# Stick-breaking attention between its neighbours: gated values, copies by bank and two convolution units moved

### Which function is being tuned?

```python
def gdn_branch(qkv, gate, a, b, conv_w, a_log, dt_bias, norm_w):
    ...
    o = gated_delta_rule(q, k, v, g, beta)
    o = o * lax.rsqrt(jnp.mean(o * o, axis=-1, keepdims=True) + EPS) * norm_w.astype(jnp.float32)
    o = o * jax.nn.silu(gate.astype(jnp.float32).reshape(shp))
    ...

def stick_breaking_branch(qkv):
    ...
        z = jnp.einsum("bqhd,bkhd->bhqk", q[:, q0:k_len], k[:, :k_len]).astype(jnp.float32) * scale
        t_idx = q0 + jnp.arange(Q_BLOCK)
        s_idx = jnp.arange(k_len)
        mask = s_idx[None, :] < t_idx[:, None]
        log_1m = jnp.where(mask, jax.nn.log_sigmoid(-z), 0.0)
        after = lax.cumsum(log_1m, axis=3, reverse=True) - log_1m
        att = jnp.where(mask, jnp.exp(jax.nn.log_sigmoid(z) + after), 0.0)
        outs.append(jnp.einsum("bhqk,bkhd->bqhd", att.astype(v.dtype), v[:, :k_len]))
    ...

def short_conv_branch(xin, gate_b, gate_c, conv_w):
    ...
```

### What was edited?

1. The table load for logarithm and exponential, and the high part of the first value unit come ahead of ScalarE's wait for the last state product.
2. TensorE runs the first value unit, two sums of squares, and then one sum ahead of each other value unit instead of behind it. The gated values' high and low parts (`gdn_value`, `lo_value`) are placed between roots and units, where they were a block after all of them.
3. VectorE's four copies of the value tokens come after all gated values, each waiting for its own bank. TensorE counts the banks.
4. The scores of pair 0 no longer wait for ScalarE's increment of `sb_att` after the gated values; they wait for the fourth root and the token copies.
5. The first two convolution units run in pair 3, in the places that the features have in the other pairs. Their splits (and that of the third) move into the pair too, and VectorE copies the first one out there. Its loop over the other 11 is unrolled.

```diff
 # TensorE, value_tokens, in the loop over banks c
+                    if q == 3 and c < 3:
+                        mm.then_inc(tok_done, 1)
...
                 pe.wait_ge(o_copied, NCH)
+                value_tokens(0)
                 for h in range(GH):
-                    value_tokens(h)
                     if h >= 2:
                         pe.wait_ge(l2_root, h - 1)
                     stats(1, bank=2 + h % 2)
+                    if h:
+                        value_tokens(h)
...
+                def conv_unit(n):
+                    u, t = U0["sc"] + n, T0["sc"] + n
+                    split_ready(u)
+                    bank_free(t)
+                    tile(u, u, 8, ps[:, t % 2, :], H).then_inc(w_used, 1)
...
                 def scores(pair):
-                    pe.wait_ge(sb_att, 8 * pair + 8)
...
-                        pe.wait_ge(sb_att, 8 * pair + (n + 13))
+                        pe.wait_ge(sb_att, 8 * pair + (n + 5))
...
-                    pe.wait_ge(val_full, V0["sb"] + pair - VF["sb"])
                     if pair == 0:
+                        pe.wait_ge(l2_root, GH)
                         pe.wait_ge(sb_v, 4)
+                    else:
+                        pe.wait_ge(sb_att, 8 * pair)
+                        pe.wait_ge(val_full, V0["sb"] + pair - VF["sb"])
                     scores(pair)
-                    if more:
-                        features(pair + 1, 0)
-                    suffixes(pair, 0)
-                    if more:
-                        features(pair + 1, 1)
-                    suffixes(pair, 1)
+                    for hh in range(2):
+                        if more:
+                            features(pair + 1, hh)
+                        else:
+                            conv_unit(hh)
+                        suffixes(pair, hh)
                     outputs(pair)
...
 # GpSimd, end of the delta rule
-                for n in range(1, 6):
+                for n in range(1, 7):
                     lo(U0["sb"] + n, U0["sb"] + n)
-                values("gdn", GH, y_hi[0], y_lo[0])
+                    if n >= 4:
+                        h = n - 4
+                        lo_value(V0["gdn"] + h, V0["gdn"] + h, y_hi[0][:, h, :], y_lo[0][:, h, :])
+                lo_value(V0["gdn"] + 3, V0["gdn"] + 3, y_hi[0][:, 3, :], y_lo[0][:, 3, :])
...
 # GpSimd and ScalarE, in the pairs
-                        if i <= 2 * SB_PAIRS:
+                        if i <= 2 * SB_PAIRS + 2:
...
 # ScalarE, end of the delta rule
+                act.preload_act_table_set(LN_EXP)
+                hi(U0["sb"] + 2, U0["sb"] + 2, 0)
                 act.wait_ge(ws_done, NCH - 1)
...
                 head_norms(all_tiles(o_t, GH), 0, P, (o_copied, NCH),
-                           between=lambda h: hi(U0["sb"] + 2 + h, U0["sb"] + 2 + h, 0))
-                values("gdn", GH, y_hi[0])
+                           between=lambda h: h and hi(U0["sb"] + 2 + h, U0["sb"] + 2 + h, 0),
+                           behind=lambda h: h and gdn_value(h - 1))
+                hi(U0["sb"] + 6, U0["sb"] + 6, 0)
+                gdn_value(2)
+                gdn_value(3)
...
 # ScalarE, start of stick-breaking
-                act.sem_inc(sb_att, 8)
-                act.preload_act_table_set(LN_EXP)
-                hi(u0 + 6, u0 + 6, 0)
...
 # VectorE
             def token_values():
-                dve.wait_ge(*u_done(U0["sb"] + 5))
                 for c in range(4):
+                    dve.wait_ge(*((tok_done, NCH + c + 1) if c < 3 else u_done(U0["sb"] + 5)))
                     dve.tensor_copy(v_all[:, c, :], ps[:, 4 + c, :]).then_inc(sb_v, 1)
...
                     ins.then_inc(l2_done, 1)
-                    if h == 2:
-                        token_values()
...
+                token_values()
...
                         if pair < SB_PAIRS - 1:
                             copy_feature(2 * pair + 2 + n)
+                        elif n:
+                            dve.wait_ge(soft_high, 8 * pair + 4)
+                            dve.wait_ge(soft_low, 8 * pair + 4)
+                            copy_tile(scc[:, 0, :], T0["sc"] % 2, U0["sc"])
...
-                unit_loop(dve, 12, 6, body, chain=link, ops=6, u0=u0)
+                for s in range(1, 12):
+                    body(s, 0)
...
 # the list of stages of TensorE, of GpSimd and of ScalarE
-            for step in (mix, delta_rule, stick_breaking, lambda: plain("sc", 12), merge, wout, ffn1, s5, glu,
+            for step in (mix, delta_rule, stick_breaking, lambda: plain("sc", 12, done=2), merge, wout, ffn1, s5, glu,
...
-                         lambda: value_units("sc", 12, y_hi[2], y_lo[2], per=6, every=3),
+                         lambda: value_units("sc", 12, y_hi[2], y_lo[2], per=6, every=3, ahead=True, held=1),
...
-            for step in (mix, delta_rule, stick_breaking, lambda: value_units("sc", 12, y_hi[2], sc_wait, per=6, every=3),
+            for step in (mix, delta_rule, stick_breaking, lambda: value_units("sc", 12, y_hi[2], sc_wait, per=6, every=3, ahead=True, held=1),
```

More of the change, by code:

```diff
@@ L656, in lead_unit, with plain @@
                     x_square(False)
-            def plain(phase, n, xs=H, v=None, k_units=1, sums=0, lead=0, hold=0, behind=None):
+            def plain(phase, n, xs=H, v=None, k_units=1, sums=0, lead=0, hold=0, behind=None, done=0):
                 u0, t0 = U0[phase], T0[phase]
@@ L693, in plain @@
                 first_tile, at_start = [v is not None], [True]
-                skip = 0
+                skip = done
                 if v is not None or sums:
@@ L1282, in values, with value_units @@
                     lo_value(V0[name] + k, V0[name] + k, hi[:, k, :], low[:, k, :])
-            def value_units(phase, n, hi, low, per=2, every=1, vals=None, ahead=False):
+            def value_units(phase, n, hi, low, per=2, every=1, vals=None, ahead=False, held=0):
                 v0 = V0[vals or phase]
@@ L1293, in body @@
                 def body(s, j):
-                    lo(j * per + (u0 + s + 2), u0 + s + 2)
+                    if s >= held:
+                        lo(j * per + (u0 + s + 2), u0 + s + 2)
                     work(s, j)
@@ L1389, in stick_breaking @@
             def stick_breaking():
-                u0, v0 = U0["sb"], V0["sb"]
-                lo(u0 + 6, u0 + 6)
+                v0 = V0["sb"]
                 for pair in range(SB_PAIRS):
@@ L1438, in next_unit, with units_behind @@
                 hi(U0[phase] + 1, U0[phase] + 1, 0)
-            def units_behind(phase, n, work=None, per=2, ahead=False):
+            def units_behind(phase, n, work=None, per=2, ahead=False, held=0):
                 u0 = U0[phase]
@@ L1445, in body @@
                     u = u0 + s + 2
-                    hi(j * per + u, u, j * per)
+                    if s >= held:
+                        hi(j * per + u, u, j * per)
                     if work:
@@ L1502, in values, with head_norms @@
                     hi_value(v, dst[:, k, :], (val_full, v + 1 - VF[name]))
-            def head_norms(tiles, l0, n, ready=None, between=None):
+            def head_norms(tiles, l0, n, ready=None, between=None, behind=None):
                 def rooted(j):
@@ L1519, in head_norms @@
                         rooted(j - 1)
+                        if behind:
+                            behind(j - 1)
                 rooted(len(tiles) - 1)
@@ L1545, in gate_tile, with value_units @@
                 act.activation(gsil[:, n, :], ps[:, (T0["gate"] + n) % 2, :], ACT.Copy).then_inc(acc_free, 1)
-            def value_units(phase, n, dst, wait, per=2, every=1, ahead=False, behind=None):
+            def value_units(phase, n, dst, wait, per=2, every=1, ahead=False, behind=None, held=0):
                 v0 = V0[phase]
@@ L1555, in work @@
                         behind(s)
-                units_behind(phase, n, work, per=per, ahead=ahead)
+                units_behind(phase, n, work, per=per, ahead=ahead, held=held)
             def mix():
@@ L1632, in delta_rule, with gdn_value @@
                 head_norms(all_tiles(o_t, GH), 0, P, (o_copied, NCH),
-                           between=lambda h: hi(U0["sb"] + 2 + h, U0["sb"] + 2 + h, 0))
-                values("gdn", GH, y_hi[0])
+                           between=lambda h: h and hi(U0["sb"] + 2 + h, U0["sb"] + 2 + h, 0),
[3 more added lines that the diff above has]
+                gdn_value(3)
+            def gdn_value(h):
+                v = V0["gdn"] + h
+                hi_value(v, y_hi[0][:, h, :], (val_full, v + 1 - VF["gdn"]))
             def stick_breaking():
```

### What does the profiler show before the change?

One profiled execution on the slowest core, in us unless ns is written; L12 is line 12 of the kernel. 1 busy time (PEld: TensorE's weight loads), 2 busy tenths in 40 slices (PEclk: granted clock), 3 DMA queues, 4 the chain that ended last, 5 costly groups with the idle time before them and its releaser, 6 DMA issues. The chain is left out here.

```text
span 2359.4 us, 31619 instructions
## 1 busy us (share of the span) xinstructions
PE 2255.2 (96%) x11865; PEld 1737.5 (74%) x11865; DVE 942.2 (40%) x1346; ACT 784.8 (33%) x1213; POOL 974.4 (41%) x505
## 2 busy tenths in 40 slices
PE   6999889999989999998989999999999999999999
PEld 3688668788757788776767788887766457888887
DVE  3475343222237636962453233332245443333300
ACT  4341462222233222222143322222365453222211
POOL 3321454545426534643214455553343003555543
PEclk9999999999999999999999999999998899999999
DMA  3220212333213333533742323332221002332322
GB/s 113 74 83 15 63 37 76 93 98 95 84 61 104 102 113 115 154 114 134 219 148 89 90 95 97 98 99 96 72 90 54 1 1 80 98 98 93 108 95 88
DMA packets 69560, 214.60 MB, mean 91 GB/s; under 512 B 15560, under 2 KB 22600, under 8 KB 67424
## 3 DMA queue, kind: packets, MB, share of 16 engines
q1 hardware_dynamic: 60816, 197.40, 26.4%
q10 hardware_dynamic: 8656, 15.98, 1.9%
HBM read 196.31 MB, written 18.87 MB: 91 GB/s over the span
## 5 line engine op out<-in xcount | busy, mean ns | idle before, releaser
L1257 POOL TENSOR_TENSOR w_lo<-w_raw,w_hi 128x1024 fp32r<-128x1024 f32 (+2 forms) x299 | 763.5, 2554 | 1110.8 <-ACT w_hi L1420 1110.7
L625 PE MATMUL ps<-h_hi,w_hi 128*128 128x512 f32 x1536 | 614.3, 400 | 46.5 <-DVE h_lo L2005 16.5
L1420 ACT ACTIVATE w_hi<-w_raw 128x1024 fp32r<-128x1024 f32 (+2 forms) x299 | 329.8, 1104 | 918.5 <-PE ps L625 880.8
L625 PE MATMUL ps<-h_hi,w_lo 128*128 128x512 f32 x1536 | 601.6, 392 | 0.0
L625 PE MATMUL ps<-h_lo,w_hi 128*128 128x512 f32 x1536 | 601.4, 392 | 0.0
L625 PEld LDWEIGHTS ps<-h_hi,w_hi 128*128 128x128 f32 x1536 | 290.3, 189 | 140.3 <-issue 46.5
L625 PEld LDWEIGHTS ps<-h_hi,w_lo 128*128 128x128 f32 x1536 | 290.3, 189 | 61.7
L625 PEld LDWEIGHTS ps<-h_lo,w_hi 128*128 128x128 f32 x1536 | 290.7, 189 | 60.9 <-issue 3.1
L625 PE MATMUL ps<-e_hi,w_hi 128*128 128x512 f32 x352 | 140.6, 399 | 1.6 <-POOL w_lo L1257 1.6
L625 PE MATMUL ps<-e_hi,w_lo 128*128 128x512 f32 x352 | 140.4, 399 | 0.0
L625 PE MATMUL ps<-e_lo,w_hi 128*128 128x512 f32 x352 | 138.8, 394 | 0.0
(11 more groups left out here) (429 smaller groups left out, 3186.1 us busy)
## 6 DMA issues: line engine op xcount, KB each, us to landing
w_raw<-in_w SPq DMA_DIRECT2D x267, 512.0 KB, 3.6
w_raw<-in_w SPq DMA_DIRECT2D x32, 704.0 KB, 4.2
w_raw<-in_w SPq DMA_DIRECT2D x12, 768.0 KB, 4.4
scratch_l<-stage ACTq DMA_DIRECT2D x16, 256.0 KB, 2.3
scratch_c<-p_buf ACTq DMA_DIRECT2D x8, 512.0 KB, 3.1
l_all<-scratch_l SPq DMA_DIRECT2D x4, 1024.0 KB, 6.2
c_pow<-scratch_c SPq DMA_DIRECT2D x4, 1024.0 KB, 7.3
toep<-scratch_t SPq DMA_DIRECT2D x4, 1024.0 KB, 8.1
```

Of the source, the lines that this page charges most:

```text
L625: mm = pe.matmul(out, w[:, slot, w0 + k, 0:m], o[:, k0 + k, :], start=first and k == 0 and n == 0, stop=last and k == k_n - 1 and n == 2)
L1257: pool.tensor_tensor(w_lo[:, slot, 0:k_n, :], w_raw[:, slot, 0:k_n, :], w_hi[:, slot, 0:k_n, :], ALU.subtract).then_inc(lo_done, 1)
L1420: act.activation(w_hi[:, slot, 0:k_n, :], w_raw[:, slot, 0:k_n, :], ACT.Copy).then_inc(hi_done, 1)
```

### What were the times without the change?

| what | value |
|---|---|
| median of three runs | 2362.03 us (2359.61 to 2363.41) |
| the profiled execution's own time | 2361.22 us |
| its span in the profile | 2359.4 us |
| TensorE (PE) busy | 2255.2 us, 96% |
| GpSimd (POOL) busy | 974.4 us, 41% |
| VectorE (DVE) busy | 942.2 us, 40% |
| ScalarE (ACT) busy | 784.8 us, 33% |
| mean granted TensorE clock | 0.98 |

### What was predicted before the run?

TensorE was taken to bound the kernel at this seam, standing still in three places with a lower clock behind. Front about 11 us plus pair 3's 7.5 make 18.5, less 0.5 to 1: 2362.0 less about 18 gives 2344 us, range 2340 to 2350.

### What happened to the run time?

The edit saved 0.76% of the run time.

The changed kernel takes 2343.82 us (median of four runs, 2343.0 to 2346.63) against 2361.99 us before (four runs, 2359.61 to 2363.41): a ratio of 0.9924, 95% interval 0.9909 to 0.9939, or 18 us less. The profiled execution took 2346.63 us, the longest of the four; its span is 2344.8 us.

What follows compares the result with a forecast made beforehand.

Steps and rivals of the forecast that it cites:

- The value units start earlier: Ahead of the first value unit: the early high part ends the wait for the first split, about 1.8 us.
- the expected 0.7 us wait for the last output copy: Ahead of the value units: some 0.7 us of waiting stays, for the last copy of the delta rule's output.
- the clock term: Behind the pause ahead of the value units: a higher clock gives as much again as the about 1.8 us.
- The scores follow the last copy by 0.8 us: Pair 0: scores follow the last bank copy by about 0.8 us, where they waited 6.8; 6.0 us gained.
- 1.4 us of clock in the scores: Scores of pair 0: higher clock gains 1.4 us; the rest of that gain is lost waiting for the softplus.
- 7.5 us in the last pair: Pair 3: two convolution units save the 5.5 us pause, a second of 0.8 and about 1.4 of low clock.
- Less 0.5 to 1 us for a late third or fourth convolution split: Convolution splits: 0.5 to 1 us lost, since their high parts now queue behind the exponentials.
- the sum: Whole seam: front about 11 us plus pair 3's 7.5 make 18.5 us, less 0.5 to 1 for late splits.

Runs made afterwards that it cites:

- pair 3 alone: Convolution units, their splits, the first copy and the unrolled loop moved into pair 3, against the kernel before; front unchanged: 2352.66 us, ratio 0.9968.

### Why was the prediction right, and where its sum was off?

The forecast was 2344 us (2340 to 2350); the kernel takes 2343.8 us, against 2362.0 before. The main cause, shown: TensorE is what this seam waits for, and the change closes three pauses of it, 2.5 us ahead of the value units, 6.8 us ahead of the first scores and 5.5 plus 0.8 us in the last pair of heads, by bringing ScalarE's, GpSimd's and VectorE's work for them earlier and by putting two convolution units into the last one. Between the last state update and the third convolution unit the trace is 19.4 us shorter. With the front alone (all but the units in the last pair) it is 11.4 us shorter and the kernel takes 2351.2 us; with the units in the last pair alone 8.1 us, and 2352.7 us, both beside 2359.9.

The steps, one by one:

- *The value units start earlier, 1.8 us, and the clock gives as much again.* Measured 2.4 us, since only some 0.2 us of the expected 0.7 us wait for the last output copy is there. With the first value unit's split (its high and low parts) put back late, the changed kernel loses 2.4 us in the pause and 1.5 us behind it, where matmuls are 0.43 us apart instead of 0.23. In the kernel before it was 1.6 us behind it: from the value units to the scores the gain is 7.5 us, of which the next step's wait is 5.9. So the clock term was set a little high, the pause a little low.
- *The scores follow the last copy by 0.8 us, 6.0 us gained.* The wait is 0.9 us, so 5.9 us were gained. This needed more of the front than the new wait. With the wait of pair 0 alone changed, the wait ahead of the scores fell from 6.8 to 1.8 us and the kernel took 2363.2 us beside 2359.9, nothing gained: ScalarE had gated values, a table load of 1.28 us and a high part of 1.06 us ahead of what TensorE needed next, and TensorE then stood for 6.2 us ahead of the next features. With the four copies all behind the last unit, instead of each behind its bank, the scores are 1.8 us later and pair 0 is 1.4 us longer. How much the early high part of the next features and the place of the gated values between the roots each give was not separated.
- *1.4 us of clock in the scores.* Measured 1.6 us from the scores of pair 0 to those of pair 1 (25.42 to 23.81).
- *7.5 us in the last pair (5.5, 0.8 and 1.4, which add up to 7.7): one unit fills the pause, the second covers what the moved splits delay.* Measured 8.0 us. With one unit there instead of two, TensorE waits 3.9 us for GpSimd's low parts, with half clock behind, and 5.7 of the 8.0 us are lost. The unit brings its successor's split into the pair, 2.4 us on GpSimd, in line ahead of the low parts that end the pause; by the traces unit and split make the second head's suffixes 1.6 us later, and the rest of the 3.9 us is idle time that only the second unit fills.
- *Less 0.5 to 1 us for a late third or fourth convolution split.* This step was mis-sized: from the third convolution unit to ScalarE's table load for the next stage it is 56.52 us before and 56.74 after, 0.2 us, and TensorE has no wait for those splits. The reason that it gave, high parts queued behind the exponentials, does not hold for the third unit, whose high part starts at 345.90 us and the first exponential at 346.85; it holds for the fourth alone. The fourth unit's low part ends at 361.20 us (358.62 and 2.58) and TensorE issues that unit's first matmul at 361.39, right behind the third's, so it came just in time.

By the traces the seam gives 19.4 us where the sum was 18.5 less 0.5 to 1, so the sum was about 1.6 us short. That the medians differ by 18.2, so near the forecast of 18, is partly luck: what lies outside the seam took back a part. In the two profiles it took 4.8 of the 19.4 us (the spans are 2359.4 and 2344.8 us): 1.25 us ahead of the last state update, the rest behind the seam. Beside the kernel before, the medians of the changed kernel and of five of the six experiments come out 0.9 to 3.4 us worse than their common points (8.7 us gained for 11.4 with the front alone, 7.3 for 8.1 with the units alone); that of the one with the late first split comes out 6.4 us better. All these comparisons rest on one profile of the kernel before, which is short outside the seam: it reaches the last state update at 225.78 us (the other seven at 225.8 to 229.8 us). Whether that is chance or the edits cost something outside the seam stays open.

The clock terms are near in size but do not come every time. The kernel before and the one with the wait alone changed are the same up to the value units and have the same pause of 2.46 us there; behind it the granted clock is 0.57 from 236 to 240 us in the one, that is half speed (1.2 of 2.4 GHz) for most of the stretch, and 1.00 in the other:

```profile
236.00:240.00 4.00, 3.88 (x10) 3.13 (x11) 2.56 (x3) 0.00 (x0) 2.35 (x1) 0.57 0.58 148
```

```profile
236.00:240.00 4.00, 3.84 (x17) 3.20 (x18) 2.64 (x3) 0.00 (x0) 2.42 (x2) 1.00 0.53 147
```

The Trainium skill, "TensorE: Matmul & The Clock Gate", section "What's actually happening", says that the number of slow matmuls at a kernel's start differs from run to run of one kernel. Behind a pause in mid-kernel these two traces agree. Two more profiles have a pause of 2.45 or 2.46 us at this place, and the clock fell in both (0.62 from 240 to 244 us with the units in the last pair alone, 0.58 from 236.5 to 240.5 us with the late first split). So a clock term of 1.5 to 1.6 us behind a pause this short was paid in three profiles of four, and the 19.4 us, in which the kernel before pays it, are at the upper end.

### What carries over to other kernels?

A wait that the trace puts down to an engine's queue may come back one step later when it is taken away, as it did here: ask what else of that engine's queue the next steps need, and move that first. When a pause is filled with a unit of other work, count the preparation that this unit's successor puts on the helper engines, and check that it does not sit in front of the work that the pause was waiting for; a second unit can be worth more than the first. Where a whole kernel varies by more than the effect, measure between common points of the traces, read the medians beside them, and keep in mind that one trace per kernel holds one outcome of what varies, the clock above all.

### What did the runs show of the hardware?

Far behind the seam, in the second block's attention, six of the eight profiles have a stretch of 34 us or more at half clock, with TensorE busy throughout. It is there in the profiles of the kernel before and of the changed one, and absent in those of the kernel with pair 3 alone and of the one with the late first split. The windows, first of the changed kernel, then of the latter:

```profile
1800.00:1850.00 50.00, 49.83 (x201) 22.11 (x200) 21.02 (x63) 21.00 (x71) 0.00 (x0) 0.69 0.02 8
```

```profile
1800.00:1850.00 50.00, 49.77 (x278) 22.94 (x276) 28.52 (x84) 28.93 (x97) 0.00 (x0) 1.00 0.03 12
```

Between ScalarE's table loads on the two sides of that attention it is 266.3 us in the changed kernel (1714.96 to 1981.22) and 251.2 us in the one with the late split (1716.42 to 1967.58), though the code there is the same. These 15.1 us are more than the 13.6 us by which the profiled run with the late split (2333.0 us) lies below that of the changed kernel (2346.6 us), though it loses 3.9 us at the seam. The other low run, 2332.6 us, has no profile; that the stretch was spared there too is likely and not shown. In the six profiles with the stretch it is 264.8 to 267.9 us between those table loads, in the two without it 251.2; everything else behind the third convolution unit takes 1719.4 to 1723.1 us in all eight. The Trainium skill, "TensorE: Matmul & The Clock Gate", section "Seeing it yourself", warns that recorded clock events can be unreliable; here the durations bear the record out. The same two score matmuls take 0.85 us in the changed kernel's timeline and 0.49 us in the other's:

```profile
1799.56 0.85 PE L1200 MATMUL ps<-kn,qn 64*128 64x384 f32 x2
```

```profile
1799.59 0.49 PE L1200 MATMUL ps<-kn,qn 64*128 64x384 f32 x2
```

All eight profiles have a pause of 2.23 us of TensorE, for `kn` from VectorE, just ahead of the first of these score matmuls. In the six the clock is at half within 1.5 us of its end, in the other two it stays at full speed. The rows of the changed kernel and of the one with the late split:

```profile
1795.37 1.13 PE L1200 MATMUL ps<-kn,qn 64*128 64x512 f32 x4 [2.23 <-DVE kn L2772]
```

```profile
1796.83 1.13 PE L1200 MATMUL ps<-kn,qn 64*128 64x512 f32 x4 [2.23 <-DVE kn L2771]
```

So the same short pause can be followed by a fall of the clock or not, as at the value units, but here the fall lasts 34 us and costs 13.6 to 16.7 us. Whether removing this pause would spare the stretch, and why the clock stays low so long behind it, stays open; no run here was made for it.
